# A per-partition scalar weight in place of a broadcast weight tensor in a depthwise convolution on GpSimd

## The diff under test

Each product of a tap, one instruction over both channel halves with the weight broadcast along the tokens as a second tensor, becomes two instructions, one for each half, with the weight as a scalar for each partition. In the first tap, the bias is added in the same instruction as a second scalar, and the first tap's separate addition goes.

```diff
-                bias_ = V(L, "conv_b", 0, 2).unsqueeze(2).to_broadcast([P, PAIRS, S])
                 for j in range(CW):
-                    w = V(L, "conv_w", 2 * j, 2).unsqueeze(2).to_broadcast([P, PAIRS, S])
-                    ch(e.tensor_tensor(tap[:], hB[:, :, j:j + S], w, ALU.mult))
-                    ins = e.tensor_tensor(acc, tap[:], acc if j > 0 else bias_, ALU.add)
-                    if j < CW - 1:
-                        ch(ins)
+                    for i in range(PAIRS):
+                        src, w = hB[:, i, j:j + S], V(L, "conv_w", 2 * j + i)
+                        if j == 0:
+                            ins = e.tensor_scalar(acc[:, i, :], src, w, V(L, "conv_b", i), ALU.mult, ALU.add)
+                        else:
+                            ins = e.tensor_scalar(tap[:, i, :], src, w, None, ALU.mult)
+                    ch(ins)
+                    if j > 0:
+                        ins = e.tensor_tensor(acc, tap[:], acc, ALU.add)
+                        if j < CW - 1:
+                            ch(ins)
                 ins.then_inc(sem("B_acc"), 1)
```

## The computation

```python
def _mixer_conv(zb, conv_w, conv_b, ln_g, ln_b):
    B, S, _ = zb.shape                        # 1, 256
    u, gate = _split(zb.astype(jnp.float32), SPLIT_B)
    h = u * jax.nn.sigmoid(gate)
    h = lax.conv_general_dilated(h, conv_w[:, None, :], window_strides=(1,),   # width 31, causal
                                 padding=[(CONV_WIDTH - 1, 0)],
                                 feature_group_count=GROUP_W) + conv_b         # 256 channels
    h = _layer_norm(h.reshape(B, S, CONV_GROUPS, GROUP_W // CONV_GROUPS), CONV_LN_EPS).reshape(B, S, GROUP_W)
    return jax.nn.silu(h * ln_g + ln_b)
```

## The kernel as it stood

| | |
|---|---|
| median of three executions | 1562.77 us |
| the profiled execution, its time | 1561.39 us |
| the profiled execution, its span | 1559.5 us |
| busy: TensorE, VectorE, ScalarE, GpSimd | 1417.1, 1150.8, 935.8, 245.0 us |
| granted TensorE clock, mean | 0.966 |
| chain that ended last, by engine | PE 71%, DVE 12%, ACT 8%, issue 5%, DMA 2%, POOL 1% |

### One profiled run, no edit

How to read it: one execution, slowest core, us unless ns; L and a number is a source line. 1 busy time by engine, 2 the same in 40 slices (tenths; PEclk the granted TensorE clock), 3 DMA queues, 4 the chain that set the end, 5 groups by cost and what they waited for, 6 DMA issues and landing times.

```text
span 1559.5 us, 29298 instructions
## 1 busy us (share of the span) xinstructions
PE 1417.1 (91%) x9750; PEld 1290.0 (83%) x9750; DVE 1150.8 (74%) x1533; ACT 935.8 (60%) x1485; POOL 245.0 (16%) x181
## 2 busy tenths in 40 slices
PE   7888889999997888799999999899899899999996
PEld 6778569999896785689889899799799798898895
DVE  5677665555577667578877788788788788888886
ACT  5521354444464215467777777777777777777676
POOL 0398000000006950000010100200200200101002
PEclk9989999999999898899999999999999999999998
DMA  8221234555351121459989898899799799899896
GB/s 292 89 68 55 68 122 161 176 187 178 109 176 50 59 69 41 162 205 325 323 300 320 308 323 314 294 337 327 284 330 338 285 326 337 287 322 328 307 316 223
DMA packets 97567, 355.66 MB, mean 228 GB/s; under 512 B 10960, under 2 KB 11360, under 8 KB 97344
## 3 DMA queue, kind: packets, MB, share of 16 engines
q1 hardware_dynamic: 97104, 352.99, 65.1%
q0 software_dynamic: 368, 1.57, 0.3%
HBM read 352.69 MB, written 1.84 MB: 227 GB/s over the span
## 4 chain that ended last, share of the span: by engine, by line
PE 71%; DVE 12%; ACT 8%; issue 5%; DMA 2%; POOL 1%; ACTq 0%; SPq 0%; DVEq 0%; POOLq 0%
PE bank L775 60%; DVE wlo L361 3%; ACT whi L356 3%; PE bank L1128 2%; PE bank L1085 1%; DMA raw<-in_wst 1%; PE bank L910 1%; PE bank L903 1%; ACT arena L720 1%; POOL xlo L425 1%; ACT arena L741 1%; PE bank L767 1%; DVE arena L1417 1%; DVE htlo L1560 1%; DVE arena L1373 0%
## 5 line engine op out<-in xcount | busy, mean ns | idle before, releaser
L775 PE MATMUL bank<-whi,xhi 128*128 128x256 f32 (+1 forms) x1896 | 564.5, 298 | 7.5 <-DVE xlo L1298 2.6
L775 PE MATMUL bank<-whi,xlo 128*128 128x256 f32 (+1 forms) x1896 | 541.8, 286 | 0.0
L775 PE MATMUL bank<-wlo,xhi 128*128 128x256 f32 (+1 forms) x1896 | 541.4, 286 | 0.0
L361 DVE TENSOR_TENSOR wlo<-raw,whi 128x1024 fp32r<-128x1024 f32 x364 | 459.5, 1267 | 69.5 <-ACT whi L356 67.2
L356 ACT ACTIVATE whi<-raw 128x1024 fp32r<-128x1024 f32 x364 | 382.7, 1053 | 154.8 <-DMA raw<-in_wst 152.0
L361 DVE TENSOR_TENSOR wlo<-arena,whi 128x1024 fp32r<-128x1024 f32 x300 | 369.5, 1232 | 72.5 <-ACT whi L356 71.8
L775 PEld LDWEIGHTS bank<-whi,xhi 128*128 128x128 f32 x1896 | 359.8, 190 | 24.5 <-issue 5.5
L775 PEld LDWEIGHTS bank<-wlo,xhi 128*128 128x128 f32 x1896 | 360.4, 190 | 10.9 <-issue 0.5
L775 PEld LDWEIGHTS bank<-whi,xlo 128*128 128x128 f32 x1896 | 360.2, 190 | 2.6
L356 ACT ACTIVATE whi<-arena 128x1024 fp32r<-128x1024 f32 x300 | 316.7, 1056 | 7.6 <-DMA arena<-in_wst 4.9
L775 PE MATMUL bank<-whi,hthi 128*128 128x512 f32 x440 | 180.4, 410 | 29.7 <-DVE htlo L1560 29.5
(11 more groups left out here) (282 smaller groups left out, 1598.5 us busy)
## 6 DMA issues: line engine op xcount, KB each, us to landing
raw<-in_wst SPq DMA_DIRECT2D x364, 512.0 KB, 4.9
arena<-in_wst SPq DMA_DIRECT2D x300, 512.0 KB, 5.0
con<-in_cons SPq DMA_DIRECT2D x1, 1414.0 KB, 10.2
h<-in_x SPq DMA_DIRECT2D x1, 1024.0 KB, 5.0
out_h<-h SPq DMA_DIRECT2D x1, 1024.0 KB, 4.1
lor<-in_lora SPq DMA_DIRECT2D x1, 768.0 KB, 11.3
ext_dram<-arena POOLq DMA_DIRECT2D x1, 768.0 KB, 6.7
bias<-ext_dram POOLq DMA_DIRECT2D x1, 512.0 KB, 5.2
```

Source lines behind the costliest of these rows:

```text
L361: e.tensor_tensor(wlo[:, n % HELD, :], landing(n, reg), whi[:, n % HELD, :].bitcast(F32), ALU.subtract).then_inc(sem("w_split"), 1)
L775: ins = mm(out_, a, b, start=start and n == 0, stop=stop_ and n == 2, skip_group_check=True)
```

## On the chip

The edit hardly moved the run time (+0.42%).

The changed kernel takes 1568.37 us, the kernel before 1563.59 us (medians of 20 runs each). The ratio of the means, 1570.2 to 1563.6 us, is 1.0042, with a 95% interval of 1.0026 to 1.0059; the medians alone give 1.0031. It is slower, by 5 to 7 us.

What follows compares the result with a forecast made beforehand. GpSimd was taken not to bound the mixer stages, VectorE to be part of the chain. Convolution zero plus freed VectorE, 1 to 2 us a layer, 3 us in all, took 1562.8 to about 1560 us, range 1549 to 1580.

Steps and rivals of the forecast that it cites:

- The cost of a pair of half products: GpSimd convolution, each tap: two 128x256 products take about 0.8 to 1.2 us where one 128x512 product took 1.04 us.
- The sum built on it: GpSimd convolution: with that pair cost it ends some 6 us earlier or 5 us later in each layer.
- The convolution stays inside its idle stretch: GpSimd before the attention squares: idle 19.10 and 20.48 us, so the convolution's shift adds zero to the end.
- VectorE is freed: VectorE's weight subtraction during the convolution: about a third of its 0.78 us excess returns, 1 to 2 us a layer.
- The strongest way to the slower side: GpSimd halves take 1.04 us each, 31 taps add 34 us, 15 beyond each idle stretch; about 1593 us; slower's chance 0.17.

Runs made afterwards that it cites:

- the run with wide products: The changed kernel with one scalar product of 128x512 per tap instead of two of 128x256, both halves using the first half's weights; 1560.1 us in one run.

## Looking back

### Why the prediction was right or wrong

The changed kernel is slower by 4.8 us (medians, 1568.4 against 1563.6 us), and this is what is left of two large terms. The measured cause of the loss: the convolution on GpSimd, which had 19 to 20 us to spare in each layer, became the last input that TensorE waits for, because a scalar product of one operation takes 0.91 us for 128x256, a pair 1.83 us, where the tensor product for both halves took 1.04 us. TensorE waited 17.9 and 14.6 us for it, in line 989, which reads the convolution's sum. With a second operation added to each product (times the weight, plus zero), the half took 0.556 us, both waits vanished, and the kernel took 1543.6 us, 21.9 us less than the kernel before beside it. With the slow form kept and seven of the 31 taps left out, it took 1538.4 us, 27.2 us less. So the waits are the loss. The gain that hides most of it: scalar products do not hold VectorE as tensor products did, and TensorE came to line 989 15.4 and 14.1 us sooner (9.8 and 11.7 us with the two-operation products, which are shorter, so that more of the subtractions met an addition, and those still hold VectorE).

- **The cost of a pair of half products, put at 0.8 to 1.2 us: wrong, and the step that failed.** I took a half to cost half the time of the whole, with one streamed input no dearer than two. The pair measured 1.83 us undisturbed and 2.16 us on average (2 x 1.079). The sum built on it was a little off as well: at 0.8 us the 31 products save 7.4 us and not 6, and the first tap's addition, 1.04 us, goes too. A price of 0.55 us for a half would have been right only for a scalar product that does two operations. The Trainium skill, page "GPSIMD Engine Reference", section "Engine selection", calls one-input work on GpSimd roughly line-rate, against two-input work at half of VectorE's speed. Here the one-operation scalar product of 128x512 took 1.57 us, and the tensor product of that size 1.04 us, so the measurements do not agree for this form.
- **The convolution stays inside its idle stretch, so its term is zero: wrong as a result.** In layer 0 it ran 25.5 us longer (114.5 us from the gating product in line 1213, which opens it, to its end, against 89.0 us). And the stretch itself shrank: with VectorE freed, TensorE came to line 989 15.4 us sooner in layer 0 and 14.1 us sooner in layer 1. An idle stretch is not fixed when the same change speeds up the engines that end it.
- **VectorE is freed: right in kind, and far too small.** I forecast 1 to 2 us a layer. VectorE's weight subtraction fell from 2.04 to 1.28 us, nearly all of its excess over the 1.23 us that one takes when GpSimd does not run, where I had given it a third. I looked at the subtraction alone and let only part of it count. Other instructions were held too, such as the four scalar multiplications of 128x256 for the gated linear attention, which went from 1.32 to 0.51 us each. In the stretch up to line 989, VectorE was busy for 14.9 and 13.0 us less in the two layers, and the stretch became 15.4 and 14.1 us shorter. TensorE's clock was no term of mine: it rose there from 0.91 to 1.00 and 0.97 of full speed, and the matmuls took 8.1 and 6.0 us less of that.
- **The strongest way to the slower side, halves of 1.04 us each and 1593 us in all: right in mechanism.** The halves took 0.91 us and the end did move behind the convolution, but the 15 us a layer gained by way of VectorE made up for most of it.
- **The total, 1560 us:** two errors of opposite sign, about 16 us lost and 15 us gained a layer, left 1568.4 us. That is inside the range of 1549 to 1580 us, but on the slower side, when a gain of 3 us was forecast. A change within 0.5% had the largest chance, 0.61, and 0.4% came out. Both held by that cancellation, which was luck, and not by the reasoning.

What stays open is why the one-operation scalar form is slower than the two-operation one on GpSimd; the runs show that it is, not why. Nor were VectorE's 14.9 us in layer 0 divided among all its instructions: the subtraction accounts for about 7 us (9 x 0.77). And no run separates the gain by the higher clock from that by the shorter pauses of TensorE; the two came together.

### What to carry to other kernels

Read the cost of an instruction form from the same form in a trace, with the same number of operations; a smaller or simpler-looking one can be the slower. When an engine with slack disturbs one on the path, changing its instructions moves both its own end and the end of its slack, so work out both before calling it off the path. And where a large expected gain or loss shows up as a few microseconds, look for two terms that cancel: here the freed VectorE alone was worth some 27 us (the run with seven taps left out), and the late convolution took 32 us of it back.

### What the runs showed of the hardware that I had not expected

- **On GpSimd a scalar product with a second operation is faster than without it.** 128x256 in fp32: 0.556 us with two operations and 0.926 us with one (medians of 120 each). 128x512: 0.76 us with two (the first tap of the run with wide products) and 1.57 us with one. The tensor product with a broadcast weight took 0.61 us and 1.04 us. By the element of a partition that is 0.8, 2.5 and 1.7 ns (two operations, one, tensor product).
- **A tensor_tensor of VectorE is held by GpSimd's tensor_tensor, but not by its tensor_scalar.** The subtraction of 128x1024 took 1.23 us when GpSimd did not run, up to 2.33 us when issued during a tensor instruction of GpSimd, and 1.24 to 1.29 us on average during a scalar one, of either size and with one operation or two. GpSimd's instructions were lengthened instead, a pair from 1.83 to 2.93 us.
- **TensorE's clock went with its pauses.** In the wait of 17.9 us the granted clock was 0.58, and the two matmuls behind it took 2.08 us instead of 1.02 us. In the stretch ahead of it, where TensorE stood idle for 11.0 us instead of 18.3 us, the clock was 1.00 instead of 0.91, and the same matmuls took 85.7 us instead of 93.8 us.
